# A hybrid decoder step: the memory rows' transposes spread over four slots of the mixer's output projection

## What was changed

The block of sixteen tiles goes. A table gives each of the slots (1, 0), (1, 1), (1, 2) and (2, 0) four tiles; behind the product of such a slot TensorE transposes them, and ScalarE and VectorE make their high and low parts behind that slot's evacuation and split. The hardware loops over i = 0 to 2 on TensorE and i = 1 to 2 on ScalarE and VectorE are written out; SyncE's program stays.

```diff
+        MEM_TURNS = {(1, 0): range(0, 4), (1, 1): range(4, 8), (1, 2): range(8, 12), (2, 0): range(12, 16)}
...
+            def memory_hi(i, j):
+
+                for t in MEM_TURNS.get((i, j), ()):
+                    act.wait_ge(*P_MM.at(f"x{t}"))
+                    nc.scalar.activation(hm_hi[:, t, :], bank[3 + t % 4][:, 0:NP], ACT.Copy, scale=param(PC_MEM, t))\
+                        .then_inc(A_MM(f"hi{t}"), 1)
+
             def mix_body(i):
                 for j in range(3):
                     evacuate(PH_MO, j, j, i, i * 3 + j, V_OUT["mix"].at(f"acc{j}", i - 1))
                     split_hi(act, PH_MO, j, i)
...
-                    if isinstance(i, int):
-                        x_again(i, j)
-                    if isinstance(i, int) and i == 0 and j == 2:
+                    memory_hi(i, j)
+                    x_again(i, j)
+                    if i == 0 and j == 2:
...
-            mix_body(0)
-            with act.Fori(1, 3) as i:
-                mix_body(i)
-            for t in range(KB):
-                act.wait_ge(*P_MM.at(f"x{t}"))
-                nc.scalar.activation(hm_hi[:, t, :], bank[3 + t % 4][:, 0:NP], ACT.Copy, scale=param(PC_MEM, t))\
-                    .then_inc(A_MM(f"hi{t}"), 1)
-            for i in (3, 4):
+            for i in range(5):
                 mix_body(i)
...
-            with pe.Fori(0, 3) as i:
+            for i in range(5):
                 for j in range(3):
...
-            for t in range(KB):
-                pe.wait_ge(*(V_MM.at(f"lo{t - 4}") if t >= 4 else A_MM.at("x1")))
-                for m in range(2):
-                    mm = turn(bank[3 + t % 4][:, m * P:m * P + P], memtok[:, m, t * P:t * P + P], P)
-                mm.then_inc(P_MM(f"x{t}"), 1)
-            for i in (3, 4):
-                for j in range(3):
-                    product(pe, PH_MO, j, j, i, MERGED_BLOCKS).then_inc(projected, 1)
+                    product(pe, PH_MO, j, j, i, MERGED_BLOCKS,
+                            each=(lambda n: V_MH.at(f"m{n // 4}")) if i + j == 0 else None).then_inc(projected, 1)
+                    for t in MEM_TURNS.get((i, j), ()):
+                        pe.wait_ge(*(V_MM.at(f"lo{t - 4}") if t >= 4 else A_MM.at("x1")))
+                        for m in range(2):
+                            mm = turn(bank[3 + t % 4][:, m * P:m * P + P], memtok[:, m, t * P:t * P + P], P)
+                        mm.then_inc(P_MM(f"x{t}"), 1)
...
                     add_squares(PH_MO, "mix", j, j, i, V_OUT["mix"].at(f"acc{(j + 2) % 3}", i if j else i - 1))
                     split_lo(dve, PH_MO, j, i)
...
+                    for t in MEM_TURNS.get((i, j), ()):
+                        dve.wait_ge(*A_MM.at(f"hi{t}"))
+                        nc.vector.scalar_tensor_tensor(out=hm_lo[:, t, :], in0=bank[3 + t % 4][:, 0:NP],
+                                                       scalar=param(PC_MEM, t), in1=hm_hi[:, t, :].bitcast(F32),
+                                                       op0=ALU.mult, op1=ALU.subtract).then_inc(V_MM(f"lo{t}"), 1)
+                    x_again(i, j)
...
-            with dve.Fori(1, 3) as i:
-                mix_body(i)
-            for t in range(KB):
-                dve.wait_ge(*A_MM.at(f"hi{t}"))
...
-            for i in (3, 4):
+            for i in range(5):
                 mix_body(i)
```

More of the change, by code:

```diff
@@ L1279, in mix_body @@
                     split_hi(act, PH_MO, j, i)
-                    if isinstance(i, int) and i == 0 and j < 2:
+                    if i == 0 and j < 2:
                         if j == 0:
@@ L1815, in _ @@
             MERGED_BLOCKS = over(h_hi, h_lo)
-            with pe.Fori(0, 3) as i:
+            for i in range(5):
                 for j in range(3):
-                    product(pe, PH_MO, j, j, i, MERGED_BLOCKS, each=(lambda n: V_MH.at(f"m{n // 4}")) if j == 0 else None)\
-                        .then_inc(projected, 1)
-            for t in range(KB):
-                pe.wait_ge(*(V_MM.at(f"lo{t - 4}") if t >= 4 else A_MM.at("x1")))
-                for m in range(2):
-                    mm = turn(bank[3 + t % 4][:, m * P:m * P + P], memtok[:, m, t * P:t * P + P], P)
-                mm.then_inc(P_MM(f"x{t}"), 1)
-            for i in (3, 4):
-                for j in range(3):
-                    product(pe, PH_MO, j, j, i, MERGED_BLOCKS).then_inc(projected, 1)
+                    product(pe, PH_MO, j, j, i, MERGED_BLOCKS,
[5 more added lines that the diff above has]
+                        mm.then_inc(P_MM(f"x{t}"), 1)
                     for t in X_AGAIN.get((i, j), ()):
@@ L2492, in mix_body @@
                         nc.vector.reciprocal(mstat[:, 6:8], mstat[:, 4:6]).then_inc(V_MM("rstd"), 1)
-            mix_body(0)
-            with dve.Fori(1, 3) as i:
-                mix_body(i)
-            for t in range(KB):
-                dve.wait_ge(*A_MM.at(f"hi{t}"))
-                nc.vector.scalar_tensor_tensor(out=hm_lo[:, t, :], in0=bank[3 + t % 4][:, 0:NP], scalar=param(PC_MEM, t),
-                                               in1=hm_hi[:, t, :].bitcast(F32), op0=ALU.mult, op1=ALU.subtract)\
-                    .then_inc(V_MM(f"lo{t}"), 1)
-            for i in (3, 4):
+            for i in range(5):
                 mix_body(i)
```

## The program it belongs to

```python
def memory_kv(mem, g, w_xkv):                       # mem: 256 memory rows of 2048
    kv = jnp.einsum('bmd,dn->bmn', rmsnorm(mem, g), w_xkv)
    return kv.reshape(B_, M, 2, X_HEADS, X_HEAD_DIM)

def token_mixer(...):
    ...
    merged = gate[:, :, 0] * bp + gate[:, :, 1] * bd + gate[:, :, 2] * bg
    y = jnp.einsum('btd,de->bte', merged.astype(h.dtype), w_mix_out)      # 2048 x 2048
    return y, new_pool, new_dil, new_gla

def decoder_layer(...):
    y, ... = token_mixer(rmsnorm(x, n_mix_pre), ...)
    x = x + rmsnorm(y, n_mix_post)
    x = x + rmsnorm(cross_attn(rmsnorm(x, n_x_pre), mem_kv, w_xq, w_xo), n_x_post)
    y, new_conv = conv_ffn(rmsnorm(x, n_ffn_pre), w_up, conv_w, conv_b, w_down, conv_hist)
    return x + rmsnorm(y, n_ffn_post), ...
```

## The kernel as it stood

| what | value |
|---|---|
| time, median of 3 (lowest, highest) | 2705.14 us (2703.39, 2705.47) |
| profiled execution: time, span | 2697.52 us, 2695.9 us |
| TensorE busy, share of the span | 2595.8 us, 96% |
| VectorE, ScalarE busy | 1549.1 us, 57%; 1233.5 us, 46% |
| granted TensorE clock, mean | 0.985 |
| start of ScalarE's evacuation of two slots that follow each other in row 0 | 1504.85 and 1510.65 us |

### One profiled run, no edit

The page is one execution under the profiler, slowest core; times in us unless marked ns, Lnnn a source line. Parts: engine busy times, 40 slices in busy tenths (PEclk is TensorE's granted clock), DMA queues, the critical chain, the costliest instruction groups (busy, mean ns, idle before and its releaser), DMA issues. The chain is left out here.

```text
span 2695.9 us, 52549 instructions
## 1 busy us (share of the span) xinstructions
PE 2595.8 (96%) x20839; PEld 2500.5 (93%) x20839; DVE 1549.1 (57%) x1943; ACT 1233.5 (46%) x1551; POOL 196.6 (7%) x307
## 2 busy tenths in 40 slices
PE   7999999999999999999999999998999999999997
PEld 5988888999999999999999988888899999999997
DVE  4556455444555555545644556455766665666666
ACT  5455554433443444433333534334555555455553
POOL 1111112000111111100000001310000000000000
PEclk9999999999999999999999999999999999999999
DMA  6778779666888888866657745855366567666563
GB/s 197 219 243 251 233 234 297 177 178 176 233 235 235 234 234 233 222 175 191 172 160 210 210 125 174 275 177 173 101 180 179 164 183 201 179 177 178 164 182 114
DMA packets 855041, 530.81 MB, mean 197 GB/s; under 512 B 13961, under 2 KB 832065, under 8 KB 854135
## 3 DMA queue, kind: packets, MB, share of 16 engines
q1 hardware_dynamic: 822583, 440.07, 59.4%
q0 software_dynamic: 27312, 86.50, 9.3%
q10 hardware_dynamic: 5032, 2.62, 0.3%
HBM read 499.79 MB, written 33.29 MB: 198 GB/s over the span
## 5 line engine op out<-in xcount | busy, mean ns | idle before, releaser
L520 DVE TENSOR_TENSOR weights_lo<-weights_raw,weights_hi 128x2048 fp32r<-128x2048 f32 x407 | 932.2, 2291 | 763.9 <-ACT weights_hi L513 762.0
L544 PE MATMUL bank<-h_hi,weights_hi 128*128 128x264 f32 x4624 | 1335.7, 289 | 18.9 <-DVE h_lo L2542 11.4
L545 PE MATMUL bank<-h_lo,weights_hi 128*128 128x264 f32 x4624 | 1316.6, 285 | 0.0
L546 PE MATMUL bank<-h_hi,weights_lo 128*128 128x264 f32 x4624 | 1315.1, 284 | 0.0
L544 PEld LDWEIGHTS bank<-h_hi,weights_hi 128*128 128x128 f32 x4624 | 876.6, 190 | 36.8 <-issue 22.8
L545 PEld LDWEIGHTS bank<-h_lo,weights_hi 128*128 128x128 f32 x4624 | 877.8, 190 | 2.0 <-issue 1.9
L513 ACT ACTIVATE weights_hi<-weights_raw 128x2048 fp32r<-128x2048 f32 x407 | 777.2, 1910 | 216.8 <-PE bank L546 207.2
L546 PEld LDWEIGHTS bank<-h_hi,weights_lo 128*128 128x128 f32 x4624 | 873.3, 189 | 0.0
L544 PE MATMUL bank<-y_hi,weights_hi 128*128 128x264 f32 x1232 | 353.5, 287 | 7.4 <-DVE y_lo L2450 3.8
L546 PE MATMUL bank<-y_hi,weights_lo 128*128 128x264 f32 x1232 | 352.1, 286 | 0.0
L545 PE MATMUL bank<-y_lo,weights_hi 128*128 128x264 f32 x1232 | 350.6, 285 | 0.0
(11 more groups left out here) (377 smaller groups left out, 2213.3 us busy)
## 6 DMA issues: line engine op xcount, KB each, us to landing
weights_raw<-in_w_in SPq DMA_DIRECT2D x177, 1024.0 KB, 7.0
weights_raw<-in_w_up SPq DMA_DIRECT2D x88, 1024.0 KB, 5.9
weights_raw<-in_w_down SPq DMA_DIRECT2D x64, 704.0 KB, 4.8
gla_state_sample<-in_state_gla POOLq DMA_DIRECT2D x32, 512.0 KB, 6.6
out_gla_s<-gla_state_sample POOLq DMA_DIRECT2D x32, 512.0 KB, 6.5
weights_raw<-in_w_br_gla SPq DMA_DIRECT2D x16, 1024.0 KB, 5.9
weights_raw<-in_w_mix_out SPq DMA_DIRECT2D x16, 1024.0 KB, 5.8
weights_raw<-in_w_xkv SPq DMA_DIRECT2D x16, 1024.0 KB, 6.0
```

The lines of the kernel that those rows point to most:

```text
L520: nc.vector.tensor_tensor(w_lo[:, r, :], raw[:, r, :], w_hi[:, r, :].bitcast(F32), ALU.subtract).then_inc(lo_ready, 1)
L544: nc.tensor.matmul(out, wh, xh, start=first and n == 0, stop=False)
L545: nc.tensor.matmul(out, wh, xl, start=False, stop=False)
L546: mm = nc.tensor.matmul(out, wl, xh, start=False, stop=last and n == len(blocks) - 1)
```

## Measured

Run time stayed within half a per cent, down by 0.37%.

| | time, median (lowest to highest) | ratio to the kernel before, 95% interval |
|---|---|---|
| before, 7 runs | 2703.39 us (2700.52 to 2705.47) | |
| after, 7 runs | 2693.81 us (2689.72 to 2697.42) | 0.9963 [0.9951, 0.9974] |

The change makes the kernel 9.6 us faster, 0.37%. The profiled execution after has a time of 2693.94 us and a span of 2692.3 us.

What follows compares the result with a forecast made beforehand. TensorE was taken to bound the kernel; 4.1 us of groups, 3.7 of wait and 0 to 2.0 of low clock replace a 10.6 us block, gaining 0.8 to 2.8 us: 2703.4 us, range 2699.0 to 2707.5.

Steps and rivals of the forecast that it cites:

- written-out loops I count as free: Mixer's loops: writing them out was put at no cost, since slots already written out run without gaps.
- The sum: Mixer: 4.1 + 3.7 + 0 to 2.0 = 7.8 to 9.8 us in place of 10.6.
- The block and its pieces: Mixer's output projection: block of sixteen tiles costs 10.6 us; four groups about 4.1, first wait 3.7, low clock up to 2.
- The way to slower: Mixer: each of four groups waits 4.6 us plus 2 us of low clock, 20 us more, 2725 us; slower: 0.10.

## Looking back

### Why the prediction was wrong

The forecast was 2703.4 us, 1.7 us under the time of before, within 2699.0 to 2707.5, and no change by the 0.2% bound the likeliest. The kernel took 2693.81 us, 9.6 us less than before in the same comparison.

**Main cause.** Writing the mixer's loops out shifted the places at which TensorE's code is fetched. In the kernel before, one packet of code came 2.5 us into a burst of 6 MB of cache loads in the cross-attention; a weight load issued 1.8 us later landed after 22.2 us, ScalarE waited 6.64 us for it, and VectorE's work for TensorE stood behind the late weights: TensorE stood idle for 2.1 and 0.9 us and then ran at the lower clock (0.50). In the changed kernel the packet comes some 3 us ahead of the burst, the load lands after 16.2 us, ScalarE's wait is 0.60 us, and TensorE does not wait there. With the loops written out alone, and the transposes where they were, the kernel took 2688.26 us beside 2697.96 us of before, a ratio of 0.9962 [0.9948, 0.9976], as the whole change with 0.9963 [0.9951, 0.9974]. With nothing but 106 idle increments of a semaphore in TensorE's program, which in the kernel before moved the code packet to 3.8 us ahead of the burst, the load landed after 16.5 us and the stage took 261.2 us in place of 269.4; the increments cost 3.4 us in the mixer, and the ratio was 0.9982 [0.9973, 0.9991]. With 160 of them in the changed kernel, which moved a packet to 3.1 us into the burst, the load landed after 21.7 us, and the time was that of before again (1.0001 [0.9990, 1.0011]); of the 10.2 us by which its trace is longer, 6.6 are this stage and 3.6 the increments in the mixer.

**The step that failed: "written-out loops I count as free".** TensorE runs without gaps in slots that are written out, as said; but the longer program moved the code packets that the DMA queues carry besides data, and the cross-attention's 8.41 us are nearly five times the mixer's 1.75 us. The sum was made up for the mixer alone. The page of before had the trace of it: its chain of waits lists the load of w_xkv with 1% of the span, the only load on that chain; the page after has no load there. I read only the stretch that the diff names.

**The block and its pieces: right.** 0.8 to 2.8 us of gain were forecast in the mixer; its stretch went from 90.71 to 88.96 us, 1.75 us. The first group waited 3.53 us for the scaled rows (forecast: about 3.7); the later groups found the low parts ready. The clock at 0.50 behind that wait was forecast to cost up to 2 us under a product: with the groups one slot later, wait and low clock were gone (granted clock 1.00), and the mixer's stretch was 5.4 us shorter, which leaves 1.9 us for the clock. A group costs 6.69 - 5.80 = 0.9 us, not 1.03: the next product starts 0.88 us after the group's first transpose, before the row of the eight ends.

**The way to slower** (each group waits as the block did, 2725 us) did not come about: three of four groups started without a wait.

**How a packet of 16 KB costs 6 us.** The trace shows the parts, not the whole. Packet shares of the kernel before, by the DMA queues' view: first the window 1703 to 1705, where the load has the engines nearly to itself, then 1707 to 1709, inside the burst.

```profile
q1 hardware_dynamic: 996, 0.51, 98.5%
q0 software_dynamic: 35, 0.10, 15.4%
...
q0 software_dynamic: 177, 0.59, 88.0%
q1 hardware_dynamic: 176, 0.09, 17.1%
```

In the gap between two pieces of the burst the load moves 996 packets in 2 us, inside the burst 176, one for each of the cache's. The Trainium skill, "DMA: Bandwidth & Descriptors", section "Queues, rings and completion order", says that each DMA engine goes round its queues packet by packet; the equal counts, 177 and 176, agree with such turns. A code packet holds one engine for some 1.2 us (7.4% of 16 engines in a window of 1 us). If that engine so misses 1.2 us of the gap, it has to make up for it at the burst's pace: 1.2 x 996/176 = 6.8 us, an estimate beside the 22.2 - 16.2 = 6.0 us measured.

The packet records of the kept traces bear out a part of this. Each 1 MB load ends with sixteen packets of 4 bytes on its queue, as many as there are DMA engines. In the kernel before, fifteen of them came 12.7 to 19.4 us after the burst's start and the last at 25.7 us; in the changed kernel with 160 increments, fifteen came from 14.0 to 20.4 us and the last at 25.6 us. In the changed kernel all sixteen were through at 19.9 us, and in the kernel before with 106 increments at 20.3 us. So one sixteenth of the load was late, and the rest was not. The records do not say which engine a packet ran on, so it is argued and not shown that this sixteenth belonged to the engine that had carried the code; that the place of the packets sets the delay is shown by the two runs with idle increments. Those shift every code packet of the stretch, and in the two late cases a second one fell 15.8 and 17.6 us into the burst; no run moves the early one alone.

**From a late load to 8.41 us.** Up to the load's issue the two traces of the stage differ by 0.16 us (89.80 us before, 89.64 after); from there to ScalarE's split of these weights by 6.04 us (22.28 and 16.24), and behind it by 2.21 us (157.36 and 155.15). Counted on TensorE, matmul by matmul, the kernel before falls 8.3 us behind between 1724 and 1757: 3.2 us at its two waits and 5.1 us in two stretches at the lower clock behind them, of 6.8 us from 1729.1 on and of 3.4 us from 1753.0 on. The changed kernel has neither the waits nor such a stretch there. The first of the two, with 24 matmuls in 6.8 us, then about the same part of the program after, with 26 in 3.52 us:

```profile
1729.10:1735.90 6.80, 6.51 (x24) 4.65 (x23) 4.39 (x12) 3.81 (x8) 2.87 (x4) 0.50 0.93 287
```
```profile
1730.48:1734.00 3.52, 3.52 (x26) 3.01 (x25) 2.14 (x4) 2.95 (x5) 1.19 (x2) 1.00 1.12 314
```

**What stays open.** Each trace is one execution, and the timed runs of one kernel lie up to 15 us apart, so how often the load is late in the timed runs is not known from them. Nor was it settled why the changed kernel with the burst spread is 5.7 us (by the ratios) under the kernel before with it. The traces show 3.4 us of it, 1.8 in the mixer and 1.6 between the mixer's norm and the load's issue, where the granted clock is at 0.50 at different places in the two; why is not known.

### What to carry to other kernels

Writing a loop out is not free of side effects even where the engine runs without a gap either way: the longer program shifts when its code is fetched, and a fetch that falls early into a burst of loads can delay a load that the next stage waits for. Where a change gains or loses far from its place, look for the code's packets in the DMA queues of that stretch, and test with idle instructions that move no work, counting what they cost where they stand. A gain of this kind belongs to the alignment and can go with the next edit; spreading the burst took the load's wait away in both kernels, whatever the code's place.

### What the runs showed of the hardware

- TensorE's code came in packets of 16 KB (87 packets, 1.43 MB after) through the DMA queues beside the data, and one took some 1.2 us. That they are TensorE's is read from the counts: 106 more instructions in its program alone made 84 packets 85. The Trainium skill, "Advanced Engine Details and Errata", section "ISA Cache", gives a line of 16 KB, 256 instructions; the packets agree in size. The written-out program is longer and needed three packets more than the one before.
- One such packet 2.5 to 3.1 us into a burst, just ahead of a load's issue, made the load land after 21.7 and 22.2 us, against 16.2, 16.5, 16.6 and 17.9 us with the packet 3.3 to 4.1 us ahead of the burst (the last two with the loops written out alone and with the transposes one slot later). In these four the next packet came 10.6 to 12.3 us into the burst.
- An increment of a semaphore in TensorE's idle time cost more than the 51 ns that I had counted: the records are 51 ns long, but their starts lie 0.15 us apart, and 66 of them, meant to fit into a wait of 4.60 us, made it 8.0 us.
- The work up to slot (1, 0) of the mixer, the same in all eight kernels, took 1517.3 to 1526.4 us in their profiled executions, so single traces are compared by stretches, not by their spans.
